# Expert rows weighted as they leave the bank, and gathers that add them to the residual themselves

## What was changed

The router makes, beside the table, an array `row_weight` with the weight of each slot of each block. It forms the weights as one-hot rows, splits them in a high and a low part and lets TensorE place them by 16 matmuls, as it does the table. The expert's result is multiplied by its slot's weight while ScalarE copies it out of the accumulators. The gathers that bring the rows back have the residual tile itself as their destination and add to it. The second gather of a tile waits for the first to land; the first choices' gathers are issued four tiles ahead. The buffers, and VectorE's multiply-and-add, are gone. The store of the residual rows ahead of layer 1's attention starts tile by tile and no longer when all are complete.

```diff
--- before.py
+++ after.py
@@ -123,9 +123,7 @@
     t.out_slot = keep(nc.sbuf_tensor("choice_slot", [P, 2 * NT], I32))
 
     t.shared = keep(nc.sbuf_tensor("shared", [P, 3 * 4 * 3 * P], F32))
-    t.first_back = [t.shared[:, i * D:(i + 1) * D] for i in range(EARLY)]
-    t.first_gathered = [t.lasting_sem(f"first_back_{i}") for i in range(EARLY)]
-    t.first_count = [0] * EARLY
+    t.back = [t.lasting_sem(f"back_{tt}") for tt in range(NT)]
     made = t.sem("const_made")
     with nc.Block() as block:
         @block.gpsimd
@@ -196,45 +194,28 @@
         eng.wait_ge(self.loaded[tt // 2], 16)
 
 
-def gather_back(t, pool, m, into, landed):
-
-    tt, c = divmod(m, 2)
-    pool.indirect_dma_start(out=into, out_offset=None, in_=t.dram[1],
-                            in_offset=bass.IndirectOffsetOnAxis(t.out_slot[:, c * NT + tt:c * NT + tt + 1], 0)).then_inc(landed, 16)
-
-
-class Combined:
-
-
-    def __init__(self, t, name, more=()):
-        self.t, self.buffers = t, t.first_back + list(more)
-        self.gathered = t.first_gathered + [t.sem(f"{name}_back_{i}") for i in range(len(more))]
-        self.base = list(t.first_count) + [0] * len(more)
-        for i in range(EARLY):
-            t.first_count[i] += len(range(i, 2 * NT, len(self.buffers)))
-        self.added = t.sem(f"{name}_added")
+def gather_back(t, pool, tt, c):
+
+    pool.indirect_dma_start(out=t.x[:, tt, :], out_offset=None, in_=t.dram[1],
+                            in_offset=bass.IndirectOffsetOnAxis(t.out_slot[:, c * NT + tt:c * NT + tt + 1], 0),
+                            compute_op=ALU.add).then_inc(t.back[tt], 16)
+
+
+class Combined(Resident):
+
+
+    def __init__(self, t, layer):
+        self.t, self.base = t, 32 * layer
 
     def gather(self, pool):
-
-        bufs = len(self.buffers)
-        for m in range(EARLY, 2 * NT):
-            if m >= bufs:
-                pool.wait_ge(self.added, m - bufs + 1)
-            gather_back(self.t, pool, m, self.buffers[m % bufs], self.gathered[m % bufs])
-
-    def add(self, dve, tt):
-        bufs = len(self.buffers)
-        for c in range(TOP_K):
-            m = 2 * tt + c
-            dve.wait_ge(self.gathered[m % bufs], 16 * (self.base[m % bufs] + m // bufs + 1))
-            if c:
-                dve.wait_ge(self.added, m)
-            dve.scalar_tensor_tensor(out=self.t.x[:, tt, :], in0=self.buffers[m % bufs],
-                                     scalar=self.t.weight[:, c, tt:tt + 1], in1=self.t.x[:, tt, :],
-                                     op0=ALU.mult, op1=ALU.add).then_inc(self.added, 1)
+        for tt in range(NT):
+            pool.wait_ge(self.t.back[tt], self.base + 16)
+            gather_back(self.t, pool, tt, 1)
+            if tt + EARLY < NT:
+                gather_back(self.t, pool, tt + EARLY, 0)
 
     def complete(self, eng, tt):
-        eng.wait_ge(self.added, 2 * (tt + 1))
+        eng.wait_ge(self.t.back[tt], self.base + 32)
 
 
 class Norm:
@@ -888,6 +869,11 @@
         in_lo = lambda a, n: moe.lo[1][:, a:a + 2 * NT * n].rearrange("p (c n) -> p c n", n=n)
         place_hot, token_hot = in_lo(0, CAP), in_lo(2 * NT * CAP, 2 * COLS)
         row_hot = junk[:, 0:2 * NT * COLS].rearrange("p (c n) -> p c n", n=COLS)
+        by_column = lambda a: a.rearrange("p (c n) -> p c n", n=COLS)
+        weight_hot = by_column(xT[:, :, :, :].rearrange("p a k n -> p (a k n)")[:, 0:2 * NT * COLS])
+        weight_parts = moe.lo[0][:, PIECE:PIECE + 4 * NT * COLS].rearrange("p (c n) -> p c n", n=2 * COLS)
+        weight_hi, weight_lo = weight_parts[:, :, 0:COLS], weight_parts[:, :, COLS:2 * COLS]
+        weight_ps = R_ps[0:CAP, 0:2 * COLS]
         listed = sb(f"{name}_listed", [CAP, COLS], F32)
         v = lambda what, *shape: sb(f"{name}_{what}", [P, *shape], F32)
         gm, gh, gs = v("gm", NT), v("gh", NT, GROUPS), v("gs", NT, GROUPS)
@@ -919,6 +905,7 @@
         owners_counted, owners_turned = s("owners_counted"), s("owners_turned")
         hot_ready, counted, slots_hot, tabled = s("hot_ready"), s("counted"), s("slots_hot"), s("tabled")
         table_ready = s("table_ready")
+        weights_hot, weights_split, weights_placed = (s(n) for n in ("weights_hot", "weights_split", "weights_placed"))
 
         with nc.Block(no_gpsimd_drain=True) as block:
             @block.sync
@@ -981,6 +968,8 @@
                     for piece in range(2):
                         act.wait_ge(moe.raw_loaded[w][piece], 16)
                         moe.high_part(act, w, piece)
+                act.wait_ge(weights_hot, 1)
+                act.copy(weight_hi, weight_hot).then_inc(weights_split, 1)
 
             @block.tensor
             def _(pe):
@@ -1042,6 +1031,10 @@
                 last.then_inc(tabled, 1)
                 pe.wait_ge(owners_counted, 1)
                 pe.matmul(owner_ps, owner[:, :], t.ident[:, :], start=True, stop=True).then_inc(owners_turned, 1)
+                pe.wait_ge(weights_split, 2)
+                for a in range(2 * NT):
+                    last = pe.matmul(weight_ps, place_hot[:, a, :], weight_parts[:, a, :], start=(a == 0), stop=(a == 2 * NT - 1))
+                last.then_inc(weights_placed, 1)
 
             @block.vector
             def _(dve):
@@ -1188,7 +1181,14 @@
                 own(ts_(moe.control[:, 0:1], running[0:1, EXPERTS - 1:EXPERTS], float(EXPERTS - 3), None, ALU.add))
                 dve.wait_ge(owners_turned, 1)
                 own(ts_(moe.control[:, 1 + EXPERTS:1 + COLS], owner_ps[:, 0:COLS - EXPERTS], float(EXPERTS - 1), None, ALU.min))
+                tt_(weight_hot, row_hot[:, :, :], over_slots(t.weight[:, :, :].rearrange("p c a -> p (c a)"), COLS), ALU.mult)\
+                    .then_inc(weights_hot, 1)
                 moe.low_part(dve, 0, 0, 0)
+                dve.wait_ge(weights_split, 1)
+                tt_(weight_lo, weight_hot, weight_hi.bitcast(F32), ALU.subtract).then_inc(weights_split, 1)
+                dve.wait_ge(weights_placed, 1)
+                own(dve.tensor_copy(listed[:, :], weight_ps[:, COLS:2 * COLS]))
+                tt_(moe.row_weight[:, :], weight_ps[:, 0:COLS], listed[:, :], ALU.add)
 
 
 
@@ -1222,8 +1222,8 @@
         v_rows = sb("a1_v_rows", [P, NT, VD], F32)
         probs = t.shared[:, 0:4 * T].rearrange("p (a b n) -> p a b n", a=2, b=2)
 
+        norm = Norm(t, "a1n", 2, sb, TO, Combined(t, 0))
         mix = sb("a1_mix", [P, 4, T], F32)
-        norm = Norm(t, "a1n", 2, sb, TO, Combined(t, "a1", (mix[:, 3, :], v_rows[:, :, :].rearrange("p a b -> p (a b)"))))
         mixed, mixT = mix[:, 0:2, :], mix[:, 2:4, :]
         bias = sb("a1_bias", [P, SPAN], F32)
         distance = norm.scratch[:, 0:2, :].rearrange("p a b -> p (a b)")[:, 0:SPAN]
@@ -1264,8 +1264,8 @@
                 norm.source.complete(sp, 1)
                 projections.load(sp, 0)
 
-                norm.source.complete(sp, NT - 1)
                 for tt in range(NT):
+                    norm.source.complete(sp, tt)
                     sp.dma_start(x_rows[tt * P:(tt + 1) * P, :], t.x[:, tt, :]).then_inc(x_stored, 16)
                 projections.sync(sp, HEADS)
                 out_proj.sync(sp)
@@ -1577,11 +1577,9 @@
 def final_norm(t, out):
 
     nc = t.nc
-    BUFS = 8
     with ExitStack() as ctx:
         sb = lambda *a: ctx.enter_context(nc.sbuf_tensor(*a))
-        back = sb("f_back", [P, BUFS - EARLY, D], F32)
-        source = Combined(t, "f", [back[:, i, :] for i in range(BUFS - EARLY)])
+        source = Combined(t, 1)
         gain_b, junk = t.gain.b, sb("f_junk", [P, D], F32)
         rows = sb("f_rows", [P, NT, D], F32)
         ssq, rms, rstd = sb("f_ssq", [P, NT], F32), sb("f_rms", [P, NT], F32), sb("f_rstd", [P, NT], F32)
@@ -1614,10 +1612,7 @@
 
             @block.vector
             def _(dve):
-                source.add(dve, 0)
                 for tt in range(NT):
-                    if tt + 1 < NT:
-                        source.add(dve, tt + 1)
                     dve.wait_ge(rms_ready, tt + 1)
                     dve.reciprocal(rstd[:, tt:tt + 1], rms[:, tt:tt + 1]).then_inc(chain, 1)
                     if tt == 0:
@@ -1643,6 +1638,7 @@
         self.table = sb(f"{name}_table", [CAP, COLS], I32)
         self.control = sb(f"{name}_control", [1, COLS + 1], I32)
         self.xg = sb(f"{name}_xg", [CAP, D], F32)
+        self.row_weight = sb(f"{name}_row_weight", [CAP, COLS], F32)
         s = lambda what: t.sem(f"{name}_{what}")
         self.gathered = t.lasting_sem(f"{name}_gathered")
         names = ("gate", "up", "down")
@@ -1772,8 +1768,8 @@
                         store(b)
 
                     wait_apart(pool, y_stored, 16 * (last + 1), pick_seen)
-                    for m in range(EARLY):
-                        gather_back(t, pool, m, t.first_back[m], t.first_gathered[m])
+                    for tt in range(EARLY):
+                        gather_back(t, pool, tt, 0)
 
 
 
@@ -1860,7 +1856,9 @@
                     def y_part(b):
```

(4 more changed lines are left out.)

## The program it belongs to

```python
x = x + hierarchical_moe(rmsnorm(x, norm_ffn[i]), ...)      # after each token mixer
# inside hierarchical_moe, for token t and its two choices e:
#   weights = group probability * (top-2 expert probabilities, divided by their sum)
#   out[t] += weight[t, e] * (silu(h[t] @ w_gate[e]) * (h[t] @ w_up[e])) @ w_down[e]
x = rmsnorm(x, norm_mix[1])       # layer 1's attention reads this after layer 0's experts
return rmsnorm(x, final_norm)     # the last stage reads this after layer 1's experts
```

## The kernel as it stood

| what | value |
|---|---|
| median of three runs | 2560.05 us |
| the profiled execution | 2553.28 us, its span 2551.3 us |
| PE busy | 2314.6 us, 91% of the span |
| DVE busy | 1866.3 us, 73% |
| ACT busy | 1549.4 us, 61% |
| POOL busy | 295.1 us, 12% |
| moved by the DMA queues | 538.52 MB, mean 211 GB/s |

### Its profile

How to read it: one execution, slowest core, us unless ns; L and a number is a source line. 1 busy time by engine, 2 the same in 40 slices (tenths; PEclk the granted TensorE clock), 3 DMA queues, 4 the chain that set the end, 5 groups by cost and what they waited for, 6 DMA issues and landing times. The chain is left out here.

```text
span 2551.3 us, 34414 instructions
## 1 busy us (share of the span) xinstructions
PE 2314.6 (91%) x11448; PEld 1751.9 (69%) x11448; DVE 1866.3 (73%) x2483; ACT 1549.4 (61%) x2037; POOL 295.1 (12%) x260
## 2 busy tenths in 40 slices
PE   7899989779999999949999999998967999999992
PEld 6666658557777777728788888876855777777771
DVE  5775582679898898967566676556367988889885
ACT  5554461448777777735555565546045877877772
POOL 0000020012121110030000000003001212212212
PEclk9999999889999999969999999999988999999996
DMA  3113011479999999952000000002147999999995
GB/s 124 26 30 126 25 66 53 165 261 401 395 396 403 398 399 404 394 170 91 25 25 25 25 25 15 10 25 66 53 165 265 404 396 395 401 397 401 403 388 210
DMA packets 132045, 538.52 MB, mean 211 GB/s; under 512 B 25776, under 2 KB 54576, under 8 KB 82832
## 3 DMA queue, kind: packets, MB, share of 16 engines
q1 hardware_dynamic: 113040, 470.67, 48.2%
q0 software_dynamic: 18944, 67.12, 7.5%
HBM read 487.54 MB, written 50.20 MB: 211 GB/s over the span
## 5 line engine op out<-in xcount | busy, mean ns | idle before, releaser
L1670 DVE TENSOR_TENSOR m_lo_gate<-m_raw_gate,m_hi_gate 128x2048 fp32r<-128x2048 f32 x132 | 297.0, 2289 | 80.8 <-ACT m_hi_gate L1665 79.9
L1670 DVE TENSOR_TENSOR m_lo_up<-shared,m_hi_up 128x2048 fp32r<-128x2048 f32 x128 | 292.1, 2284 | 3.0 <-ACT m_hi_up L1665 2.9
L1670 DVE TENSOR_TENSOR m_lo_down<-m_raw_down,m_hi_down 128x2048 fp32r<-128x2048 f32 x124 | 279.1, 2283 | 4.2 <-ACT m_hi_down L1665 4.2
L1665 ACT CAST m_hi_down<-m_raw_down 128x2048 fp32r<-128x2048 f32 x124 | 236.2, 1907 | 36.9 <-DMA m_raw_down<-in_moe_w_down_dram 34.2
L1665 ACT CAST m_hi_up<-shared 128x2048 fp32r<-128x2048 f32 x128 | 244.5, 1911 | 14.1 <-DMA shared<-in_moe_w_up_dram 13.3
L1665 ACT CAST m_hi_gate<-m_raw_gate 128x2048 fp32r<-128x2048 f32 x132 | 246.4, 1908 | 3.4 <-DMA m_raw_gate<-in_moe_w_gate_dram 3.3
L1787 PE MATMUL m_G<-m_hi_gate,m_x_hi 128*96 128x512 f32 x512 | 205.2, 401 | 11.3 <-DVE m_x_lo L1897 11.3
L1787 PE MATMUL m_U<-m_hi_up,m_x_hi 128*96 128x512 f32 x512 | 205.2, 401 | 0.0
L1788 PE MATMUL m_G<-m_hi_gate,m_x_lo 128*96 128x512 f32 x512 | 204.8, 400 | 0.0
L1674 POOL DMA_INDIRECT m_xg<-hn_rows,m_pick x62 | 154.6, 2494 | 423.3 <-PE m_XT L1800 423.3
L1789 PE MATMUL m_G<-m_lo_gate,m_x_hi 128*96 128x512 f32 x512 | 203.5, 397 | 0.0
(11 more groups left out here) (385 smaller groups left out, 4978.2 us busy)
## 6 DMA issues: line engine op xcount, KB each, us to landing
m_raw_gate<-in_moe_w_gate_dram SPq DMA_DIRECT2D x128, 1024.0 KB, 10.5
shared<-in_moe_w_up_dram SPq DMA_DIRECT2D x128, 1024.0 KB, 12.1
m_raw_down<-in_moe_w_down_dram SPq DMA_DIRECT2D x124, 1024.0 KB, 11.9
out_rows<-m_y POOLq DMA_DIRECT2D x64, 384.0 KB, 8.0
a1n_rows<-in_diff_w_qkv_dram SPq DMA_DIRECT2D x21, 512.0 KB, 5.2
out_rows<-gain_b SPq DMA_DIRECT2D x1, 8064.0 KB, 36.8
x_res<-in_x_dram SPq DMA_DIRECT2D x4, 1024.0 KB, 9.9
a0n_rows<-in_swa_w_o_dram SPq DMA_DIRECT2D x8, 512.0 KB, 3.2
```

Of the source, the lines that this page charges most:

```text
L1665: act.copy(self.hi[w][:, cut], self.raw[w][:, cut]).then_inc(self.hi_done[w], 1)
L1670: eng.tensor_tensor(self.lo[w][:, cut], self.raw[w][:, cut], self.hi[w][:, cut].bitcast(F32), ALU.subtract)\
```

## Measured

Slower: a run takes 1.4% more time than it did.

The changed kernel takes 2592.41 us (median of four runs, 2590.55 to 2596.16), the kernel before 2559.89 us: a ratio of 1.0139, 95% interval 1.0127 to 1.0151, or 32.5 us more.

What follows compares the result with a forecast made beforehand. VectorE's adds pace the norms before; afterwards the adding gathers, reading residual and bank at 400 GB/s, end last. +5 +10 +3 is +18, less a few of overlap: between +10 and +18, so 2570 us, range 2545 to 2584.

Steps and rivals of the forecast that it cites:

- some overlap: A few us taken off the sum of +18 for overlap with the norms' other work, giving between +10 and +18.
- Removing VectorE's adds frees the norms: Both norms: VectorE sets the pace, 2.67 us per tile for two weighted adds; without its adds the gathers end last.
- the prediction's other side: Both norms: adding gathers run at the plain ones' pace, -6 -10 +3 gives 2547 us; chance of faster 0.35.
- An adding gather costs 2.6 us of all engines: Both norms: each adding gather reads residual and bank, 1.05 MB at 400 GB/s, 2.6 us, 42 us for 16.
- The final norm grows by 10 us: Final norm: last gather lands at 2510.3 + 42 + 3 = 2555, 10 us later than the last add now.
- 42 us of gathers: Each norm: 16 adding gathers at 2.6 us each, at 400 GB/s.
- 3 us for which it names no ground: Final norm: 3 us added to 2510.3 + 42 for the last landing at 2555.
- The norm after layer 0 grows by 5 us: Norm ahead of layer 1's attention: last gather lands at 1156, 5 us later than the last add now.
- the sum of 42 and 6 us: Norm ahead of layer 1's attention: 42 us of gathers plus some 6 for weights and x rows sharing the engines.
- The routers cost 3 us: End of both routers: 16 matmuls (2.81 us), two passes, two small copies, partly hidden; 1.5 us a layer, 3 in all.
- The scaled eviction costs what the copy did: Expert result's copy out of the accumulators: scaling it by the weight adds no cost.

Runs made afterwards that it cites:

- the weight half alone: Kernel before plus router's row_weight and scaled eviction; plain gathers and VectorE's adds kept, with constant 1 for the weight: 2560.89 us, ratio 1.0007.

## Afterwards

### Why the prediction was wrong

The prediction said 2570 us, range 2545 to 2584; the kernel takes 2592.41, slower as forecast but by 32.5 us and not by 10.

The main cause of the measured outcome is the addition inside the transfer. A gather that adds occupies the DMA engines for about twice the time of a plain one: the 16 of the final norm took 43.2 us of all 16 engines, and 22.3 us with the addition alone taken out. With the same order, waits and destinations that norm then fell from 56.8 to 36.3 us, and the kernel from 32.5 to 14.2 us over the kernel before. With the addition taken out of the 16 gathers after layer 0 (a single run, on other data), the stretch from those gathers to layer 1's routing table fell from 826.3 to 808.9 us. Together 37.9 us. That the extra time is a second read, of the residual, fits the rate (388 GB/s if it is counted, 386 without any addition) but no counter shows it.

The forecast was reached by a sum of three terms: 5 us for the norm after layer 0, 10 for the final norm, 3 for the routers, less some overlap. The first two failed; they measured 15.7 and 15.8. Point by point:

- *Removing VectorE's adds frees the norms.* With plain gathers and no adds the final norm takes 36.3 us against 41.0 with adds, 4.7 less where the prediction's other side had 6, and the first stretch 808.9 against 810.6, 1.7 less where it had 10. In the latter ScalarE still waited 3.6 us for the weights and 9.1 for landings.
- *An adding gather costs 2.6 us of all engines.* Right: 43.2 us for 16 are 2.7 each, against 1.4 for a plain one. The Trainium skill ("Collectives: The Full Stack", "The bandwidth ceiling: the fold count and why AG ≠ RS ≠ AR") puts a reducing transfer's cost down to two source reads and about half the rate, not to the addition; the trace agrees, with 388 GB/s moved once the residual's read is counted and 386 without any addition.
- *The final norm grows by 10 us.* This is a failed step: a term was left out of the sum. It was 42 us of gathers and 3 us for which it names no ground, and nowhere has it that the 8 output tiles, 4.2 MB, pass through the same full engines. They took 10.8 us of all 16 engines (10.3 before), beside 43.2 for the gathers: 54 busy us in a stage of 56.9. Of the 10.8 us, 7.0 went before the gathers' last packet, which ended 50.2 us after the first gather's issue: 43.2 and 7.0. The last tile was squared from 50.7 on and not from 45. In the kernel before they took 10.3 us in a stage whose engines were busy for only 82%, and VectorE set its pace. Measured: +15.8.
- *The norm after layer 0 grows by 5 us.* The other failed step, and of another kind. The landing itself was forecast well: the sum of 42 and 6 us has the last rows land 48 us after the first gather, and the gathers' last packet ended after 48.1. In part that was luck: the x rows' stores, 4.2 MB or 10.5 us at 400 GB/s, would not have fitted into the 6 us, but they came wholly behind the gathers, since SyncE was held for 18.1 us at the issue of a weight load. What failed is taking this landing for what the norm waits for. The attention's first product also needs the projection weights, whose time to land was not considered: 24.9 us after issue and not 12.3. ScalarE stood 7.5 us at their cast, which stands ahead of its last two squares in program order. So the first product came 56.8 us after the first gather and not 41.8: 15 of the 15.7 us of this stretch. With plain gathers it came after 39.3. How much of it a weight load that lands in time would give back stays open: asking for the weights 22 us sooner made them land only 2 us sooner among the adding gathers, and gave 2.4 us back.
- *The routers cost 3 us.* With the weight half alone the kernel took 3.2 us more (ratio 1.0007, 0.9995 to 1.0020), which can't be told from zero and does not contradict 3. The matmuls took the 2.81 us forecast; part of the new work hid under the row gather: the first transpose came 1.4 us later, where 1.5 was forecast.
- *The scaled eviction costs what the copy did.* Nearly: 1.11 us where the copy took 1.01.

Not the cause: the order and the chain. With all eight first choices issued ahead, so that GpSimd never waited for a landing, the final norm took 56.1 us and not 56.8, and the kernel 29.6 us over before and not 32.5. Since the issue of an adding gather is also longer (1.55 us, not 0.94), one may ask if that is the limit: it is not, since 16 issues at 1.85 us are 30 us, and when they ran without a break the last ended 20 us before ScalarE could begin the last tile.

The 31.5 us of the two stretches are 37.9 for the addition less 6.4 that the rest of the change gains there (4.7 and 1.7, mostly VectorE's adds). This is a way to divide them and no check on them, since both parts are differences to the same plain stages. What is left of the difference of the traces, 6.8 us, lies ahead of the first gathers and in the experts' stages; the trace of the kernel before is itself 6.6 us under that kernel's median, so most of it may be chance. In the kernels that weight the rows as they leave the accumulators, an experts' stage of 32 blocks took 590.9 to 597.3 us, mean 593.6, against 590.3 and 591.8 before. How much of those 2 to 3 us per layer is the weight path stays open.

### What to carry to other kernels

Letting a DMA add to its destination does not make the addition free: here it took the work off VectorE and nearly doubled the time of each gather on the DMA engines (1.4 to 2.7 us). It lost where those engines were already 82% busy and taking VectorE's adds away was worth only 5 us; whether it pays where they have room, no run here shows. Before such a change, sum all bytes of the stage, the stores and prefetches that overlap it too, count the adding ones twice, and divide by the rate that the busiest slices show. Then ask what else the next stage needs beside the rows: a small load in the same queues, and an engine that works in program order and waits for it.

### What the runs showed of the hardware

The 16 gathers of 128 rows of 4 KB that end the kernel, with the same 2304 packets and 8.39 MB counted, took 43.2 us of all 16 DMA engines where they add and 22.3 us where they do not. The profile's counted bytes do not tell them apart; the share of time does.

The granted clock of TensorE in the last expert block varied from layer to layer and run to run. In the kernel before both layers' last product ran at a granted clock of 1.00 (2.4 GHz); in the changed one TensorE fell to 1.2 GHz within it, and from 1099.7 to 1102.7 a matmul took 0.63 us and not 0.39. Layer 0's last product, before and then after, as stretches of the trace (us of PE, PEld, DVE, ACT and POOL, granted clock, DMA share, GB/s):

```profile
1096.00:1102.20 6.20, 5.77 (x24) 3.78 (x24) 0.05 (x1) 0.13 (x1) 0.23 (x1) 1.00 0.22 63
```

```profile
1098.00:1105.70 7.70, 7.36 (x24) 4.71 (x24) 0.01 (x1) 0.00 (x0) 0.20 (x1) 0.78 0.17 51
```

Ahead of it the engine had worked at 1.00 without a break, then stood for about 2 us (1.89 and 2.07) for VectorE's low part, in both kernels. The fall costs 1.6 us: ScalarE waits 8.3 and not 6.7 us for the product. It came in 8 of the 14 layers of these seven traces, in none with all first choices ahead, and in one of two with the weight half alone; what decides it stays open. It explains 1.6 us in each of the changed kernel's layers, and is part of why the experts' stages vary.
